# Prompt attention reads its bias tables from shifted copies in DRAM instead of turning strips over on TensorE

**Profiler page.** One profiled execution on the slowest core, in us unless ns is written; L12 is line 12 of the kernel. 1 busy time (PEld: TensorE's weight loads), 2 busy tenths in 40 slices (PEclk: granted clock), 3 DMA queues, 4 the chain that ended last, 5 costly groups with the idle time before them and its releaser, 6 DMA issues. The chain is left out here.

```text
span 3219.9 us, 46783 instructions
## 1 busy us (share of the span) xinstructions
PE 2870.9 (89%) x17162; PEld 2612.6 (81%) x17162; DVE 1286.1 (40%) x2979; ACT 842.7 (26%) x1580; POOL 439.1 (14%) x570
## 2 busy tenths in 40 slices
PE   7999997999995998769589998769979999999998
PEld 6888997998894667535368887569968999999998
DVE  7555312344343774235255555344452222122221
ACT  4221111111211444334245444232222221011110
POOL 1111002122112332077200000000011000000000
PEclk8999998999995999879889877889989999999999
DMA  3222123322316664277410100154211112211122
GB/s 125 94 67 81 64 91 105 103 73 96 102 47 175 198 197 132 68 212 210 102 59 24 47 24 27 59 196 147 109 67 40 39 46 94 97 51 46 45 101 82
DMA packets 193414, 301.15 MB, mean 94 GB/s; under 512 B 41399, under 2 KB 146294, under 8 KB 192174
## 3 DMA queue, kind: packets, MB, share of 16 engines
q1 hardware_dynamic: 165042, 223.08, 22.3%
q0 software_dynamic: 20400, 63.59, 5.7%
q10 hardware_dynamic: 7820, 12.55, 1.1%
HBM read 231.66 MB, written 71.03 MB: 94 GB/s over the span
## 5 line engine op out<-in xcount | busy, mean ns | idle before, releaser
L2610 PE MATMUL tr_ps<-tr_act_in_r,tr_w_hi 128*128 128x364 f32 (+1 forms) x2496 | 485.4, 330 | 0.0
L2610 PEld LDWEIGHTS tr_ps<-tr_act_in_r,tr_w_hi 128*128 128x128 f32 x2496 | 426.9, 189 | 0.0
L2610 PE MATMUL tr_ps<-tr_wide_r,tr_w_hi 128*128 128x364 f32 (+1 forms) x1632 | 316.9, 329 | 0.0
L2610 PE MATMUL tr_ps<-tr_act_in_r,tr_w_r 128*128 128x364 f32 (+1 forms) x1248 | 278.0, 331 | 31.2 <-POOL tr_act_in_r L2591 23.9
L2610 PEld LDWEIGHTS tr_ps<-tr_wide_r,tr_w_hi 128*128 128x128 f32 x1632 | 278.6, 188 | 0.0
L2610 PEld LDWEIGHTS tr_ps<-tr_act_in_r,tr_w_r 128*128 128x128 f32 x1248 | 217.3, 189 | 34.8 <-issue 24.6
L2761 DVE TENSOR_TENSOR tr_w_r<-tr_w,tr_w_hi 128x1024 fp32r<-128x1024 f32 (+2 forms) x76 | 103.7, 1366 | 330.9 <-ACT tr_w_hi L2683 330.9
L63 PE MATMUL hg_ps<-tokens_hi,hg_gw_r 128*128 128x364 f32 (+1 forms) x576 | 195.9, 340 | 27.2 <-POOL hg_gw_r L2144 18.4
L65 PE MATMUL hg_ps<-tokens_hi,hg_gw_hi 128*128 128x364 f32 (+1 forms) x576 | 191.7, 333 | 0.0
L64 PE MATMUL hg_ps<-tokens_r,hg_gw_hi 128*128 128x364 f32 (+1 forms) x576 | 191.5, 332 | 0.0
L2610 PE MATMUL tr_ps<-tr_wide_r,tr_w_r 128*128 128x364 f32 (+1 forms) x816 | 181.0, 330 | 10.9 <-DVE tr_w_r L2761 10.9
(11 more groups left out here) (514 smaller groups left out, 5379.7 us busy)
## 6 DMA issues: line engine op xcount, KB each, us to landing
cc_pages<-cache_in SPq DMA_DIRECT2D x256, 128.0 KB, 3.3
tr_w<-w_gate_up_in SPq DMA_DIRECT2D x44, 512.0 KB, 3.4
sa_v_pages<-cache_in POOLq DMA_DIRECT2D x256, 64.0 KB, 2.4
sa_k_pages<-cache_in SPq DMA_DIRECT2D x256, 64.0 KB, 2.3
proj_feat<-hg_g_stage POOLq DMA_DIRECT2D x24, 544.0 KB, 3.8
tr_act_in<-proj_feat SPq DMA_DIRECT2D x24, 544.0 KB, 5.0
hg_gw<-w_gates_in SPq DMA_DIRECT2D x24, 512.0 KB, 3.4
tr_w<-w_down_in SPq DMA_DIRECT2D x16, 704.0 KB, 4.1
```

The lines of the kernel that those rows point to most:

```text
L2610: last = pe.matmul(ps[:, 3 * bs + c, 0:z - a], wp, xp[:, k, a:z], start=(k == 0 and n == 0), stop=(k == len(tiles) - 1 and n == 2))
```

**Old kernel.**

| | us |
|---|---|
| median of 3 executions | 3226.48 |
| lowest and highest | 3195.09, 3227.96 |
| the profiled execution | 3221.39 |
| its span, first to last instruction | 3219.9 |
| TensorE products busy in the span | 2870.9 (89%) |
| VectorE, ACT, POOL busy | 1286.1, 842.7, 439.1 |

**Task.**

```python
def rel_bucket(dist):
    n = jnp.maximum(dist, 0)
    exact = N_BUCKETS // 2
    nf = jnp.maximum(n, 1).astype(F32)
    large = exact + (jnp.log(nf / exact) / math.log(MAX_DIST / exact) * (N_BUCKETS - exact)).astype(jnp.int32)
    return jnp.where(n < exact, n, jnp.minimum(large, N_BUCKETS - 1))
...
bias = rel_bias.astype(F32)[rel_bucket(dist)]        # per head
s = q . k + bias                                      # masked where dist < 0, or dist >= WINDOW in the window
p = softmax(s);  o = p @ v
...
o_c = g[:, :, 0] * o_cmp + g[:, :, 1] * o_sel + g[:, :, 2] * o_win
```

**Change tried.** The compression stage's ACT queue, in steps 8 to 15, writes each head's strip 128 times into a new DRAM tensor `strip_copies` [8, 128, 2048], one DMA per head and step, and in step 15 the window strip's columns 384 to 640 into `strip_copies_w` [8, 128, 256]. The prompt stage reads a table with a row pitch one element short of the copies' (2047 and 255), from column 127 on: row p starts p columns earlier, which is the right direction. So `flip`, its product, the copies out of PSUM and the semaphores between them are gone, and `tables` and `far` have two buffers, one per head in turn. The loads of the stage's start are in another order, with three semaphores in place of one: keys, then head 0's queries and tables, the gates, then identity and values, then head 1. ACT rounds keys and queries first and takes the gates' exponential afterwards; VectorE takes the low halves first. TensorE waits for the values only before the first value product. The number of loads per head and their sizes stay.

```diff
--- before.py
+++ after.py
@@ -1022,6 +1023,16 @@
                 act.wait_ge(taken, nth[("strip", n)] + 1)
                 act.dma_start(strips[n // 4, :, n % 4 * BANK:(n % 4 + 1) * BANK], strip_out[:, n % 2]).then_inc(strip_stored[n % 2], 16)

+            def copy_strip(h):
+                if h == 0:
+                    for x in range(2):
+                        act.wait_ge(strip_stored[x], 16 * (NSTRIP // 4))
+                act.dma_start(copies[h], strips[0, h:h + 1].to_broadcast([P, STRIP])).then_inc(copied, 16)
+                if h == NH - 1:
+                    for x in range(2):
+                        act.wait_ge(strip_stored[x], 16 * (NSTRIP // 2))
+                    act.dma_start(copies_w, strips[1, :, 384:384 + 2 * P].unsqueeze(1).to_broadcast([NH, P, 2 * P])).then_inc(copied, 16)
+
...
+                    if m == 5 and NSTRIP <= i < NSTRIP + NH:
+                        copy_strip(i - NSTRIP)
...
@@ -1064,6 +1077,7 @@
...
             act.wait_ge(win_stored, 48)
+            act.wait_ge(copied, 16 * (NH + 1))

         @block.tensor
...
@@ -1724,12 +1738,9 @@
...
-        flip = sb("flip", [P, P])
         ident = sb("ident", [P, P])
-        strip = sb("strip", [P, 2, TW])
-        strip_w = sb("strip_w", [P, 2, P])
-        table = sb("table", [P, TW])
-        far_w = sb("far_w", [P, P])
+        tables = sb("tables", [P, 2, TW])
+        far = sb("far", [P, 2, P])
...

         @block.sync
         def _(sp):
-            consts = [(flip[:], flip_in), (ident[:], ident_in), (vc[:], v_cmp)]
             halves = (slice(0, HD), slice(HD, P))
+
+            def load_head(h):
+                for half in halves:
+                    sp.dma_start(q_t[half, h % 2], heads_t[h * HD:(h + 1) * HD, 0:TP]).then_inc(head_in[h % 2], 16)
+                pitch = copies.shape[2] - 1
+                sp.dma_start(tables[:, h % 2], bass.AP(tensor=copies.tensor, offset=copies[h, 0, P - 1:P].offset, ap=[[pitch, P], [1, TW]])).then_inc(head_in[h % 2], 16)
+                pitch = copies_w.shape[2] - 1
+                sp.dma_start(far[:, h % 2], bass.AP(tensor=copies_w.tensor, offset=copies_w[h, 0, P - 1:P].offset, ap=[[pitch, P], [1, P]])).then_inc(head_in[h % 2], 16)
+
             for g in range(NG):
                 for half in halves:
...
-            for dst, src in consts:
-                sp.dma_start(dst, src).then_inc(S["const_in"], 16)
-            for h in range(NH):
+                    sp.dma_start(ks_t[half, g], heads_t[4 * P + g * HD:4 * P + (g + 1) * HD, 0:TP]).then_inc(S["keys_in"], 16)
+                    sp.dma_start(kw_t[half, g], heads_t[5 * P + g * HD:5 * P + (g + 1) * HD, 0:TP]).then_inc(S["keys_in"], 16)
+                    sp.dma_start(kc_t[half, g, 0:NB], kt_cmp[g * HD:(g + 1) * HD, :]).then_inc(S["keys_in"], 16)
+            load_head(0)
+            sp.dma_start(gates[:].rearrange("p n a h -> p n (a h)"), tok[0:TP, C_NGATE:C_NGATE + 24].rearrange("(n p) c -> p n c", p=P)).then_inc(S["gates_in"], 16)
+            sp.dma_start(ident[:], ident_in).then_inc(S["values_in"], 16)
+            sp.dma_start(vc[:], v_cmp).then_inc(S["values_in"], 16)
+            for n, c in enumerate((512 + 384, 1024 + 128)):
+                sp.dma_start(v_all[:, n], qkv[0:TP, c:c + P].rearrange("(n p) c -> p n c", p=P)).then_inc(S["values_in"], 16)
+            for h in range(1, NH):
                 if h >= 2:
                     sp.wait_ge(S["tile_set"], NT * (h - 1))
...
+                load_head(h)

...
@@ -1798,12 +1819,11 @@

         @block.tensor
         def _(pe):
-            pe.wait_ge(S["const_in"], N_CONST)
...
@@ -1864,28 +1884,20 @@

             for h in range(NH):
                 pe.wait_ge(head_in[h % 2], 64 * (h // 2 + 1))
-                for n in range(NTB):
-                    a, z = n * BANK, min((n + 1) * BANK, TW)
-                    if h >= 1:
-                        pe.wait_ge(S["sel_neg"], NT * h)
-                        pe.wait_ge(S["win_neg"], NT * h)
-                    pe.matmul(ps[:, n, 0:z - a], flip[:], strip[:, h % 2, a:z], start=True, stop=True)
-
-                pe.matmul(ps[:, NTB - 1, FAR:FAR + P], flip[:], strip_w[:, h % 2], start=True, stop=True).then_inc(S["flip_mm"], 1)
-                pe.wait_ge(S["table_set"], h + 1)
                 pe.wait_ge(S["k_split"], 3)
                 pe.wait_ge(S["q_split"], h + 1)
-                for i in range(NT):
-                    scores(h, i)
-                    if h or i:
-                        values(*divmod(h * NT + i - 1, NT))
-            values(NH - 1, NT - 1)
+                for n in range(h * NT, (h + 1) * NT):
+                    scores(n)
+                    if n == 1:
+                        pe.wait_ge(S["values_in"], N_VALUES)
+                    if n >= 1:
+                        values(n - 1)
+            values(NH * NT - 1)

         @block.scalar
         def _(act):
-            act.wait_ge(S["const_in"], N_CONST)
-            act.activation(gates[:], gates[:], ACT.Exp, scale=-1.0).then_inc(S["gate_exp"], 1)
             act.wait_ge(S["k_zero"], 1)
+            act.wait_ge(S["keys_in"], N_KEYS)
             for k_hi, k_t in ((ks_hi, ks_t), (kw_hi, kw_t), (kc_hi, kc_t)):
                 act.activation(k_hi[:], k_t[:], ACT.Copy).then_inc(S["k_hi"], 1)

@@ -1894,6 +1906,8 @@
                 act.activation(q_s[:, h % 2], q_t[:, h % 2], ACT.Copy).then_inc(S["q_hi"], 1)

             queries_hi(0)
+            act.wait_ge(S["gates_in"], 16)
+            act.activation(gates[:], gates[:], ACT.Exp, scale=-1.0).then_inc(S["gate_exp"], 1)

             def copy_probs(n):
...
@@ -1931,6 +1945,16 @@

         @block.vector
         def _(dve):
+            for n, (k_lo, k_t, k_hi) in enumerate(((ks_lo, ks_t, ks_hi), (kw_lo, kw_t, kw_hi), (kc_lo, kc_t, kc_hi))):
+                dve.wait_ge(S["k_hi"], n + 1)
+                dve.tensor_tensor(k_lo[:], k_t[:], k_hi[:], ALU.subtract).then_inc(S["k_split"], 1)
...
+            queries_lo(0)
             dve.wait_ge(S["gate_exp"], 1)
...
+                table, far_w = tables[:, h % 2], far[:, h % 2]
+                if n % NT == 0:
+                    dve.wait_ge(head_in[h % 2], 64 * (h // 2 + 1))
...
             for h in range(NH):
-                dve.wait_ge(S["flip_mm"], h + 1)
-                for n in range(NTB):
-                    a, z = n * BANK, min((n + 1) * BANK, TW)
-                    dve.tensor_copy(table[:, a:z], ps[:, n, 0:z - a])
-                dve.tensor_copy(far_w[:], ps[:, NTB - 1, FAR:FAR + P])
-                dve.drain().then_inc(S["table_set"], 1)
-                for i in range(NT):
-                    bias_and_max(h, i)
-                    if h or i:
-                        finish(*divmod(h * NT + i - 1, NT))
-                    if i == NT // 2 + 1 and h + 1 < NH:
+                for n in range(h * NT, (h + 1) * NT):
+                    bias_and_max(n)
+                    if n >= 1:
+                        finish(n - 1)
+                    if n % NT == NT // 2 + 1 and h + 1 < NH:
                         queries_lo(h + 1)
-            finish(NH - 1, NT - 1)
+            finish(NH * NT - 1)
```

More of the change, by code:

```diff
@@ L804, in compress_stage @@
 def compress_stage(nc, cache, page_table, tok, w1_in, w2_in, pe_in, qk_norm, mean_in, ident_in, rep_in, pick_in, rel_ext, onehot,
-                   win_cache, st, kt_out, v_out, rows_out, qkv, heads_t, strips, win_p, win_s):
+                   win_cache, st, kt_out, v_out, rows_out, qkv, heads_t, strips, copies, copies_w, win_p, win_s):
     NU = PAST // 256
@@ L1703, in _, with prompt_attention_stage @@
             selected_out(NP2 - 1)
-def prompt_attention_stage(nc, heads_t, qkv, tok, strips, kt_cmp, v_cmp, flip_in, ident_in, out_rows):
+def prompt_attention_stage(nc, heads_t, qkv, tok, copies, copies_w, kt_cmp, v_cmp, ident_in, out_rows):
     NT = TP // P
@@ L1778, in _ @@
+            for h in range(1, NH):
                 if h >= 2:
                     sp.wait_ge(S["tile_set"], NT * (h - 1))
-                for half in halves:
-                    sp.dma_start(q_t[half, h % 2], heads_t[h * HD:(h + 1) * HD, 0:TP]).then_inc(head_in[h % 2], 16)
-                sp.dma_start(strip[:, h % 2], bass.AP(tensor=strips.tensor, offset=strips[0, h, 0:1].offset, ap=[[1, P], [1, TW]])).then_inc(head_in[h % 2], 16)
-                sp.dma_start(strip_w[:, h % 2], bass.AP(tensor=strips.tensor, offset=strips[1, h, 384:385].offset, ap=[[1, P], [1, P]])).then_inc(head_in[h % 2], 16)
+                load_head(h)
@@ L1915, in _ @@
             for h in range(NH):
-                for i in range(NT):
-                    n = h * NT + i
+                for n in range(h * NT, (h + 1) * NT):
+                    i = at(n)[1]
                     hi = (i + 1) * P
@@ L1933, in _ @@
         def _(dve):
-            dve.wait_ge(S["gate_exp"], 1)
-            dve.tensor_scalar(gates[:], gates[:], 1.0, None, ALU.add)
-            dve.drain()
-            dve.reciprocal(gates[:], gates[:])
```

(14 more changed lines are left out.)

42 lines of the change are left out of this document (20 added, 22 removed).

**After the run.** The kernel now needs 2.5% less time.

| | before | after |
|---|---|---|
| median of 4 runs | 3216.33 us (3195.09 to 3227.96) | 3137.29 us (3132.63 to 3138.82) |
| ratio, 95% interval | | 0.9748 (0.9712 to 0.9785) |
| span of the profiled execution | 3219.9 us | 3137.3 us |
| prompt stage, first load to end of its last value product | 450.9 us | 366.6 us |
| compression stage, first page load to the next stage's first load | 389.0 us | 389.7 us |

What follows compares the result with a forecast made beforehand. The prediction took barrier-separated stages as additive and TensorE, never long idle but below full clock, as the prompt stage's bound. Start 9.7, changes of head 44.7 and clock 28.7 sum to 83.1 off 3221.4: 3138 us, range 3110 to 3180.

Steps and rivals of the forecast that it cites:

- stage's start: Prompt stage's first loads: with keys, queries and tables first, the first bias comes 9.7 us earlier; bounds 5 to 11.
- seven changes of head: Prompt stage between heads: without flip, copies and wait, 7 x 6.38 = 44.7 us go; bounds 41 to 45.
- regained clock: TensorE in the prompt stage's heads: of 43.7 us lost to a fallen clock, 28.7 come back; ends 0 and 43.7.
- compression stage: Table copies on ACT's queue: hidden behind POOL's waits for TensorE, cost 0 us; bounds 0 to 7.
- a sign of being wrong: Compression stage: POOL waiting for pages was listed among what would show the prediction wrong; no size given.
- Rival 4: Compression stage: the broadcast copies crawl at 74 us each, 341 us slower, 3562 us; chance 0.04.
- Rival 1: Prompt stage: the clock stays full in all seven heads, 98.1 us off, 3123 us; chance 0.15.
- Rival 2: Prompt stage: small tiles make the clock's losses, which stay; 54.4 us off, 3167 us; chance 0.19.
- Rival 3: Prompt stage: without the flip's dense products every head's small tiles run at half clock, no change, 3221 us; chance 0.08.

Runs made afterwards that it cites:

- e2: New kernel with the old order of loads and the old waits for all constants (tables alone): 3142.20 us, 0.9752 of before.
- e5: New kernel with each of the eight table copies written three times, twice to places nobody reads: 3155.98 us, 0.9786 of before.
- e8: New kernel plus 13 products that nobody reads on TensorE ahead of the first scores: 3134.43 us, 0.9724 of before.
- e9: New kernel with the keys of heads 0 to 3 loaded and split first, the others behind the values: 3130.83 us, 0.9720 of before.
- e11: New kernel with the window copies moved from the compression stage's end into the prompt stage, behind the third head's loads: 3119.26 us, 0.9686 of before.
- e4: New kernel plus, at the start of heads 1 to 7, one short product, five VectorE copies and TensorE's wait for them: 3235.81 us, 1.0010 of before.
- e6: New kernel plus unread products where TensorE waits for ACT's copies in tiles 0 to 3 of heads 1 to 7: 3121.47 us, 0.9675 of before.
- e7: New kernel plus unread transposes where TensorE waits for ACT's copies in tiles 0 to 3 of heads 1 to 7: 3122.61 us, 0.9684 of before.
- e3: New kernel plus nine dense products of the flip's shapes at the start of heads 1 to 7, nobody waiting for them: 3160.62 us, 0.9809 of before.
- e10: New kernel with first-group keys first, unread products ahead of first scores, between the first two tiles' scores and in every head's small tiles: 3112.82 us, 0.9667 of before.
- e12: New kernel with first-group keys first, unread products at the start and in all heads' small tiles, and window copies in the prompt stage: 3096.79 us, 0.9609.

**Why the prediction was right, step by step.**

| term | predicted | measured in the profile |
|---|---|---|
| stage's start | 9.7 | 10.9 to the first value product, 10.5 to the first bias |
| head 0 | not in the sum | -3.2 |
| seven changes of head | 44.7 | 44.5 |
| regained clock | 28.7 | 32.1 |
| compression stage | 0 | -0.7 (-2.6 by the medians of all such profiles, 392.3 for 389.7) |
| other stages | 0 | -1.0 |
| sum | 83.1 | 82.6 |

The sum is right to 1 us by luck in part: the start and head 0 together are 2.0 us under their term, the clock 3.4 over its own, and the stages set at 0 cost 1.7.

- **Changes of head: right.** Heads 1 and 3 of before, at full clock, took 46.7 us, a head at full clock now 40.34: 6.36 each. Nothing came in the pause's place.
- **Clock: right in kind and nearly in size.** The sum had two heads in five fall again, at 5.4 us. The new kernel shows three of seven at 3.8. Over the six kernels with tables and neither fill nor products in heads 1 to 7 (after, e2, e5, e8, e9, e11) it is 16 heads of 42, at 4.3 us on average (68 us in all). So the share was right, though it came from five heads that stood behind a pause, which no longer exists; the size, taken from two of them, was too large by a quarter.
- **Start: the loads were right** (keys 12.8 us behind the stage's first load, 12.9 in the sum; the query copy 17.6, for 19.1). **What the sum left out is head 0's clock:** of an earlier start at half clock, 3.2 us went into head 0 itself. Set against e2, the new order was worth 0.8 us on top of the tables at the stage's start and head 0 together, and 4.2 in e4's profile, where the same instructions got the clock back sooner.
- **Compression: nearly the right number, wrong cover.** The 2 to 3 us that the copies cost at most, by nine profiles, lie in the bounds, 0 to 7. The step named POOL's waits for TensorE, and these did give way; POOL did wait for pages, 14.7 us for 5.6, which the prediction had named as a sign of being wrong, and it cost no more than these 2 to 3 us. The cover that mattered was one that the step did not list: the small loads on SP's queue, which share the DMA engines with the copies and whose slack went from 22.4 to 8.5 us. e5 used it up, and 16.6 us more under the window copies.
- **Rival 4** (the copies crawl) fails for the tables: 1.05 MB in 8 us. The copy of the far tables came nearer to it, with 0.77 MB in 12 us beside the small loads; the sum priced it as one of the others.
- **Rival 1** (no head falls, 3123) is what e6 and e7 make true: 3121.5 and 3122.6. It needed the small tiles' waits filled, not the pause removed alone.
- **Rival 2** (the losses stay, 3167) fails: 43.7 us of losses became 11.5. Its reason was half right: all that is left in heads 1 to 7 is made by the small tiles.
- **Rival 3** (half clock in every head for want of the dense product) fails: no head of the new kernel behind head 0 stays at half clock without the dense product, three fall with it too (e3), and transposes will do (e7). Its price was real, though: in e4, behind a pause, each of six heads lost the 14 us that it named.

**What to carry to other kernels.**

Price a pause of the busiest engine with the head of work behind it at either clock level, and not by its own length: 3.65 us of pause cost another 14.0 in e4. Where an engine must wait for short moments, work that nobody reads may be cheaper than the wait (15 us here for 63 small products). Where added DMAs are to be hidden, list for each queue on the same DMA engines what it still has to issue before the stage can end, and not only the engine that waits for data.

**What the runs showed of the hardware that was not expected.**

- Transposes in TensorE's waits kept the granted clock at 1.00 through six heads, and with products the heads were as long (e7, e6).
- The same instructions up to the end of head 0 got the clock back 39 us behind the stage's first load in one profile and 47 in six others, 3.4 us of difference (e4, after).
- A wait of 3.16 us behind one short product was followed by 0.50 for some 30 us in each of six heads, though TensorE was busy for 7.73 of the first 8.00 us of them (e4). A wait of 0.72 us in small tiles was followed by 0.50 too.
- While ACT's queue copied 4 MB from DRAM to DRAM, both queues moved 54 packets in 16 us, ACT's with 3.48 MB and SP's with 0.00, and one small load on SP's queue took 17.02 us to issue, for 0.58 otherwise (e5).
- The four runs of the kernel before scattered over 33 us, those of the new kernel over 6, of e6 over 5, of e10 over 3, but of e8 over 18 and of e12, with no fall in its profile, over 9. That the clock's falls make the scatter was not tried.
